# A two-layer hybrid decoder trunk: first tiles taken slice by slice, x loaded twice, single scratch rows, scans in place

## The edit

A layer's first two weight tiles (four PSUM tiles) are multiplied slice by slice, each slice behind its own event (`getw2`, `slices`); the rest waits for all slices as before. `xb` of a group's beginning has a casting DMA of its own on GpSimd's queue (`loadxb`), issued for the first group behind the first two weight tiles and after the fifth, and for the second group when the last norm of the first begins. The last norm works in place in `xa`, and `y` is gone. At the start `xa` and the tables are loaded after the first gated tile. The scratch pool has 8 single rows where it had 4 pairs; who needs two takes them together (`Take`). The recurrent layer's scan writes over its input `u`, and its scratch row is returned before the scan.

```diff
-        FP = Pool("fp", [(fp_t[i], Buf(f"fp{i}")) for i in range(NFP)])
+        FP = Pool("fp", [(fp_t[i][:, j, :], Buf(f"fp{i}_{j}")) for i in range(NFP) for j in range(2)])
...
         def init():
-            yield ths[0].xb0[6]
+            yield gate["ev"]
+            ptab_b.r["gate"] = gate["tok"]
+            ctab_b.r["gate"] = gate["tok"]
...
         def loader():
             for i in range(NG * NIT):
-                if i == 1:
-                    yield ths[0].xb0[3]
                 if i == 2:
-                    yield ths[0].xb0[5]
+                    yield from loadxb(ths[0], 0, ths[0].xb, ths[0].xbS)
+                if i == 5:
+                    yield from loadxb(ths[1], 0, ths[1].xb, ths[1].xbS)
...
+        def loadxb(th, g, exb, exbS):
+
+            ci, c0 = th.ci, th.c0
+            o = xcols(g, ci)
+            for kc in range(KC):
+                yield Dma("pool", xb_t[:, kc, c0:c0 + CN], xT_d[:, kc, o:o + CN], xb_b[ci][kc], True, 192)
+                exb[kc].on = True
+            if th.samp:
+                o = xcols(g, 2)
+                yield Dma("pool", xb_t[:, :, PG:T], xT_d[:, :, o:o + SCOL], xb_b[2], True, 96)
+                exbS.on = True
...
         def loadx(th, g, kc, exb, exa):
...
-            if g == 0 and ci == 1:
+            if g == 0:
                 yield gate["ev"]
                 xa_b[ci][kc].r["gate"] = gate["tok"]
             yield Dma("sync", xs, xT_d[:, kc, o:o + CN], xa_b[ci][kc], True, 256)
-            if kc % 2:
-                yield cp("pool", xb_t[:, kc, c0:c0 + CN], xs, (xa_b[ci][kc],), (xb_b[ci][kc],))
-            else:
-                yield act(xb_t[:, kc, c0:c0 + CN], xs, AF.Copy, (xa_b[ci][kc],), (xb_b[ci][kc],))
-            exb[kc].on = True
             yield ts("dve", xs, xs, ALPHA, None, MUL, None, (xa_b[ci][kc],), (xa_b[ci][kc],))
...
-            yt, yb = y
-            yield act(yt[:, kc, :], yt[:, kc, :], AF.Identity, (yb[kc], ptab_b), (yb[kc],), bias=lb, scale=lg)
+            yield act(z, z, AF.Identity, (zb, ptab_b), (zb,), bias=lb, scale=lg)
             o = xcols(g, ci)
-            yield Dma("sync", yT_d[:, kc, o:o + CN], yt[:, kc, :], yb[kc], False, 256, True)
+            yield Dma("sync", yT_d[:, kc, o:o + CN], z, zb, False, 256, True)
...
+            if final and g + 1 < NG:
+                sc.spawn(loadxb(th, g + 1, exb, exbS), -0.5)
...
+        def getw2(th):
+
+            one = yield from getw(th)
+            i = th.pos + 1
+            if th.ci == 1:
+                yield lambda: ths[0].pos > i
+            yield lambda: loaded[i]
+            return one, (ring_t[i % RING], ring_b[i % RING])
+
+        def slices(th, groups):
+
+            c0, xbb = th.c0, xb_b[th.ci]
+            for kc in range(KC):
+                yield th.xb[kc]
+                for out, ob, lhs, wb in groups:
+                    yield mm(out, ob, [(lhs(kc), xb_t[:, kc, c0:c0 + CN])], [wb, xbb[kc]], start=(kc == 0), stop=(kc == KC - 1))
...
         def ffn(th, idx, final, g, pre=None):
-            yield from wait_x(th)
             r = regs[ci]
+            yield th.xb[0]
             r.reset()
...
+            pair = yield from getw2(th)
+            first = []
+            groups = []
+            for j in range(2):
+                its = []
+                w3 = pair[j][0][:].rearrange("p (k c) -> p k c", k=KC)
+                for a in range(2):
+                    it = yield PS
+                    its.append(it)
+                    groups.append((it[0][:, :], it[1], lambda kc, w3=w3, a=a: w3[:, kc, a * 128:(a + 1) * 128], pair[j][1]))
+                first.append(its)
+            yield from slices(th, groups)
+            for j in range(2):
+                sc.spawn(ffn_evac(th, j, first[j][0], first[j][1], h, hb[j], ev[j]), -1)
+            yield from wait_x(th)
             for j in range(FJ):
...
         def rec_scan(th, g, F, a, ab, xc, gh, ghb, evg, evf):
-            sq, hs, fb = fp[0][:, 0, 0:n], fp[0][:, 1, 0:n], fp[1]
+            sq, fb = fp[0][:, 0:n], fp[1]
+            hs = u
...
             yield tt("dve", u, u, sq, MUL, (ub, fb), (ub,))
+            FP.put(fp)
...
             yield Op("dve", lambda e: e.tensor_tensor_scan(out=hs, data0=a, data1=u, initial=hc_t[:, F:F + 1], op0=MUL, op1=ADD),
-                     (ab, ub, hc_b[F]), (fb,), 0.1 + n * 0.0022)
+                     (ab, ub, hc_b[F]), (ub,), 0.1 + n * 0.0022)
```

More of the change, by code:

```diff
@@ L215, in put, with __init__ @@
         self.free.append(it)
+class Take:
+    def __init__(self, pool, n):
+        self.pool, self.n = pool, n
+        self.name = pool.name
 class Op:
@@ L337, in run @@
                             self.advance(s, it)
+                            moved = True
+                            break
+                    elif isinstance(r, Take):
+                        if len(r.pool.free) >= r.n:
+                            its = sorted(r.pool.free, key=lambda x: max(x[1].wt, x[1].rt))[:r.n]
+                            for it in its:
+                                r.pool.free.remove(it)
+                            self.advance(s, its)
                             moved = True
@@ L873, in loadxS @@
             yield Dma("sync", xs, xT_d[:, :, o:o + SCOL], xa_b[2], True, 128)
-            yield act(xb_t[:, :, PG:T], xs, AF.Copy, (xa_b[2],), (xb_b[2],))
-            exb.on = True
             yield ts("dve", xs, xs, ALPHA, None, MUL, None, (xa_b[2],), (xa_b[2],))
@@ L940, in out_pass, with ln_tail @@
                 sc.spawn(evacS(itS, half, zcS, th.xaS), -1)
-        def ln_tail(th, kc, idx, final, g, y, exb, exa):
+        def ln_tail(th, kc, idx, final, g, exb, exa):
             ci, c0 = th.ci, th.c0
@@ L966, in ln @@
             q = yield PS
-            fp = yield FP
-            S, vv = fp[0][:, 0, 0:CN], fp[0][:, 1, 0:CN]
-            fb = fp[1]
+            f1, f2 = yield Take(FP, 2)
+            S, vv = f1[0][:, 0:CN], f2[0][:, 0:CN]
+            Sb, fb = f1[1], f2[1]
             zs = [xa_t[:, oc, c0:c0 + CN] for oc in range(KC)]
@@ L978, in ln @@
                 if oc == 1:
-                    yield tt("pool", S, zs[0], zs[1], ADD, (zb[0], zb[1]), (fb,))
+                    yield tt("pool", S, zs[0], zs[1], ADD, (zb[0], zb[1]), (Sb,))
                 elif 1 < oc < KC - 1:
-                    yield tt("pool", S, S, zs[oc], ADD, (fb, zb[oc]), (fb,))
+                    yield tt("pool", S, S, zs[oc], ADD, (Sb, zb[oc]), (Sb,))
             p = yield PS
-            yield mm(p[0][:, :], p[1], [(onesf_t[:], S), (onesf_t[:], zs[KC - 1])], (onesf_b, fb, zb[KC - 1]))
+            yield mm(p[0][:, :], p[1], [(onesf_t[:], S), (onesf_t[:], zs[KC - 1])], (onesf_b, Sb, zb[KC - 1]))
             yield act(vv, p[0][:, :], AF.Square, (p[1],), (fb,))
@@ L988, in ln @@
             yield act(vv, vv, AF.Exp, (fb,), (fb,), scale=-0.5)
-            yield stt("dve", S, p[0][:, :], -1.0, vv, MUL, MUL, (p[1], fb), (fb,))
+            yield stt("dve", S, p[0][:, :], -1.0, vv, MUL, MUL, (p[1], fb), (Sb,))
             PS.put(p)
[L991 to L997, removed]
             left = [KC]
@@ L1001, in apply @@
                 yield tt("dve", zs[kc], zs[kc], vv, MUL, (zb[kc], fb), (zb[kc],))
[L1002 to L1005, removed]
+                yield tt("dve", zs[kc], zs[kc], S, ADD, (zb[kc], Sb), (zb[kc],))
                 left[0] -= 1
                 if left[0] == 0:
-                    FP.put(fp)
-                yield from ln_tail(th, kc, idx, final, g, y, exb, exa)
+                    FP.put(f1)
+                    FP.put(f2)
+                yield from ln_tail(th, kc, idx, final, g, exb, exa)
             for kc in range(KC):
@@ L1035, in lnS @@
             if final:
-                yield lambda: hasattr_y(th)
-                yt, yb = th.yS
-                yield tt("pool", yt, tS_t[:], Bt, ADD, (tS_b, ptab_b), (yb,))
+                yield tt("pool", z, tS_t[:], Bt, ADD, (tS_b, ptab_b), (zb,))
                 o = xcols(g, 2)
-                yield Dma("sync", yT_d[:, :, o:o + SCOL], yt, yb, False, 128, True)
-                th.yS = None
+                yield Dma("sync", yT_d[:, :, o:o + SCOL], z, zb, False, 128, True)
                 if g + 1 < NG:
@@ L1049, in lnS @@
             exa.on = True
-        def hasattr_y(th):
-            return th.yS is not None
-        ths[1].yS = None
         def begin_ln(th, idx, final, g, need):
@@ L1116, in ffn @@
                 its = []
-                for a in range(2):
+                for a in range(2 if j > 1 else 0):
                     it = yield PS
@@ L1121, in ffn @@
                              [wb] + xb_b[ci])
-                sc.spawn(ffn_evac(th, j, its[0], its[1], h, hb[j], ev[j]), -1)
+                if its:
+                    sc.spawn(ffn_evac(th, j, its[0], its[1], h, hb[j], ev[j]), -1)
                 if th.samp:
@@ L1189, in rope @@
                 p1b = p2b = its[0][1]
-            fp = yield FP
-            t1, t2, fb = fp[0][:, 0, 0:n], fp[0][:, 1, 0:n], fp[1]
```

(58 more changed lines are left out.)

## The program it belongs to

```python
def trunk(x, ...):
    for layer in range(2):
        x = layer_norm(ALPHA * x + 0.5 * swiglu(x, ffn1_w_in[layer], ffn1_w_out[layer]), ...)
        m = retention_mixer(x, ...) if layer == 0 else rglru_mixer(x, ...)
        x = layer_norm(ALPHA * x + m, ...)
        x = layer_norm(ALPHA * x + 0.5 * swiglu(x, ffn2_w_in[layer], ffn2_w_out[layer]), ...)
    return x, ...            # and the states

def rglru_mixer(...):        # core of it
    a = jnp.exp(log_a)
    u = jnp.sqrt(-jnp.expm1(2.0 * log_a)) * (i * xc)
    h_t = a_t * h_(t-1) + u_t            # scan over time
    y = (gate_br * hs) @ w_out
```

## Where the time went without the edit

| | before |
|---|---|
| median of 3 runs | 3379.06 us |
| profiled execution's own time | 3402.35 us |
| its span (slowest core) | 3400.8 us |
| spans of the 8 cores | 3366.9 to 3400.8 us |
| TensorE (PE) busy | 3110.1 us, 91% |
| VectorE (DVE) busy | 1450.9 us, 43% |
| ScalarE (ACT) busy | 1093.0 us, 32% |
| GpSimd (POOL) busy | 705.5 us, 21% |

### Profiler output for the unedited kernel

One profiled execution on the slowest core, in us unless ns is written; L12 is line 12 of the kernel. 1 busy time (PEld: TensorE's weight loads), 2 busy tenths in 40 slices (PEclk: granted clock), 3 DMA queues, 4 the chain that ended last, 5 costly groups with the idle time before them and its releaser, 6 DMA issues.

```text
span 3400.8 us, 54465 instructions; the slowest of 8 cores (3366.9 to 3400.8 us)
## 1 busy us (share of the span) xinstructions
PE 3110.1 (91%) x19104; PEld 1461.1 (43%) x19104; DVE 1450.9 (43%) x2637; ACT 1093.0 (32%) x1848; POOL 705.5 (21%) x916
## 2 busy tenths in 40 slices
PE   7999999899999976899899989998899999859996
PEld 3444344344444432344344444443344444324443
DVE  2117556631151197621321266555313313886113
ACT  2114433431131167311321144444212212663112
POOL 2022322210200234310210232222002002332011
PEclk9999999999999988899999999998999999879998
DMA  7532555434434323134544425554344343222441
GB/s 141 101 69 49 138 143 146 125 57 75 69 62 77 64 47 60 34 69 75 131 93 96 79 60 143 139 146 119 63 75 69 64 70 66 42 50 40 75 75 52
DMA packets 106955, 284.59 MB, mean 84 GB/s; under 512 B 16320, under 2 KB 16960, under 8 KB 106432
## 3 DMA queue, kind: packets, MB, share of 16 engines
q0 software_dynamic: 53280, 191.13, 33.3%
q1 hardware_dynamic: 53408, 89.98, 8.2%
HBM read 427.51 MB, written 44.65 MB: 139 GB/s over the span
## 4 chain that ended last, share of the span: by engine, by line
PE 83%; issue 5%; DVE 5%; ACT 4%; DMA 2%; POOL 0%; DVEq 0%; ACTq 0%; SPq 0%; POOLq 0%
PE ps L720 83%; DVE s_xa L755 2%; ACT s_fp L749 1%; DMA s_xa<-xT 1%; ACT s_xb L749 1%; PE ps L730 1%; ACT s_regA L749 1%; ACT s_regC L749 1%; ACT L749 1%; DMA s_regC<-sret 1%; DVE s_regB L760 0%; ACT s_regB L749 0%; DVE s_fp L1595 0%; DMA ret_s<-s_regC 0%; DVE s_regB L755 0%
## 5 line engine op out<-in xcount | busy, mean ns | idle before, releaser
L720 PE MATMUL ps<-s_xb,s_wb 128*128 128x512 bf16 (+1 forms) x10944 | 1757.9, 318 | 137.7 <-ACT s_xb L749 80.5
L720 PEld LDWEIGHTS ps<-s_xb,s_wb 128*128 128x128 bf16 x10944 | 820.3, 98 | 1055.6 <-issue 268.2
L156 POOL DMA_DIRECT2D s_wb<-wts x370 | 203.6, 551 | 1938.2 <-PE ps L720 1716.9
L749 ACT ACTIVATE s_sa<-ps 128x512 bf16<-128x512 f32 (+2 forms) x376 | 218.6, 582 | 1013.4 <-PE ps L720 1013.2
L720 PE MATMUL ps<-s_regB,s_wb 128*128 128x32 bf16 (+1 forms) x3856 | 500.7, 279 | 9.7 <-ACT s_fp L749 4.6
L720 PE MATMUL ps<-s_regA,s_wb 128*128 128x512 bf16 x1928 | 452.6, 383 | 45.0 <-DVE s_regA L755 38.8
L755 DVE TENSOR_TENSOR s_regB<-ps,s_sa 128x512 bf16<-128x512 f32 (+2 forms) x200 | 131.3, 657 | 555.6 <-PE ps L720 542.5
L720 PEld LDWEIGHTS ps<-s_regB,s_wb 128*128 128x128 bf16 x3856 | 249.9, 97 | 265.4 <-issue 30.1
L749 ACT ACTIVATE s_zq<-s_xa 128x512 bf16<-128x512 f32 x192 | 120.8, 629 | 594.0 <-DVE s_xa L760 479.9
L755 DVE TENSOR_TENSOR s_regA<-ps,s_sa 128x512 bf16<-128x512 f32 x176 | 121.7, 691 | 444.4 <-PE ps L720 430.6
L720 PEld LDWEIGHTS ps<-s_regA,s_wb 128*128 128x128 bf16 x1928 | 179.8, 98 | 250.2 <-issue 63.7
(11 more groups left out here) (115 smaller groups left out, 2067.3 us busy)
## 6 DMA issues: line engine op xcount, KB each, us to landing
s_wb<-wts POOLq DMA_DIRECT2D x354, 512.0 KB, 5.7
s_regC<-sret SPq DMA_DIRECT2D x128, 256.0 KB, 4.2
ret_s<-s_regC SPq DMA_DIRECT2D x128, 256.0 KB, 2.8
s_xa<-xT SPq DMA_DIRECT2D x32, 256.0 KB, 9.2
yT<-s_regA SPq DMA_DIRECT2D x16, 256.0 KB, 4.4
yT<-s_regB SPq DMA_DIRECT2D x16, 256.0 KB, 2.5
s_wb<-wts POOLq DMA_DIRECT2D x8, 416.0 KB, 5.1
s_regC<-rot SPq DMA_DIRECT2D x2, 1056.0 KB, 8.7
```

The costliest lines, as they stand in the source:

```text
L156: self.prog[eng].append(("o", lambda e, o=out, i=in_: e.dma_start(out=o, in_=i), d.h, 16))
L720: ins = e.matmul(out, l, r, start=(start and i == 0), stop=(stop and i == n - 1))
L749: return e.activation(out=out, in_=in_, func=func, **kw)
```

## A guess before measuring

TensorE was taken to bound the kernel, busy 3110.1 of 3400.8 us. Gains of 16 + 45 + 8 + 10 + 5 = 84 us gave 3379 - 84 = 3295 us; predicted 3298 us, range 3255 to 3345 us.

## Measured

| | before | after |
|---|---|---|
| median (each of 4 runs) | 3378.43 us | 3293.34 us |
| range of the runs | 3372.85 to 3383.19 us | 3292.65 to 3295.16 us |
| profiled execution's own time | 3402.35 us | 3292.83 us |
| its span (slowest core) | 3400.8 us | 3291.2 us |
| TensorE busy | 3110.1 us, 91% | 3056.6 us, 93% |

The account below looks back on a forecast made before the run.

Parts of the forecast that it names:

- The norms, counted at 45 us: In 15 TensorE waits for a norm's last slice, 64.5 us, four matmuls are left, not 32: about 3 us each, 45 us.
- The boundary, counted at 16 us: Between the two token groups, x of its own can be loaded early, taking away nearly all of the longest wait, 16.0 us.
- Slices that trickle in hold up the other thread: At 24 starts, held PSUM banks and TensorE's in-order queue stall other work about 5 us; about 3465 us; slower 0.06.
- The start, counted at 8 us: TensorE's first wait, 21.3 us, where weights and x share the DMA rings: 8 us of it gained.
- The end, counted at 10 us: Final norm in place: slices follow every 1.5 us instead of 4.5 us, for some four slices, 10 us gained.
- The recurrent layer, counted as a gain of 5 us: Eight single scratch rows instead of four double ones let more gates and scans run at once: 5 us gained.

## Looking back

### Why the prediction was right in sum, and which of its terms were not

The forecast was 3298 us, from a sum of five gains, 84 us (3379 less 84 is 3295); measured were 3293.34 us, 85 us faster (ratio 0.975, 0.9733 to 0.9766). **The main cause is the slices: first tiles that are multiplied slice by slice behind the norms.** The kernel before with the slices alone had a ratio of 0.9775 (0.975 to 0.98); all of the change but the slices was slower than before, 1.0102 (1.0059 to 1.0145; on the undisturbed cores 3392 to 3397 us against 3361 to 3374). That the sum came out is luck in part: one term was too small, two had the wrong sign, and one gain was not in it. TensorE's idle time by stages, core 3, in us (a stage's length less busy time, from windows of the two traces):

| what was counted | forecast gain | idle before | idle after | gain |
|---|---|---|---|---|
| the norms: retention and the two FFNs behind it, both groups | 45 | 86.0 | 34.9 | 51.1 |
| the boundary between the groups | 16 | 22.8 | 3.9 | 18.9 |
| the start | 8 | 22.3 | 26.0 | -3.7 |
| the last FFN with the end | 10 | 41.5 | 27.0 | 14.4 |
| the recurrent layer, both groups | 5 | 119.0 | 141.1 | -22.1 |
| the same matmuls in less busy time | none | | | 20.2 |

*The norms, counted at 45 us: right in mechanism, too small.* In these six stages 1833.6 us became 1770.5 (63.1 us less), and with the slices alone the same 1770.5 us. The step that failed was to price only the waits named after the last slice of x (80.5 us), at 3 us each. The same norm also showed up under other names: TensorE stood 13.43 us behind the first retention for a pass of VectorE, ahead of four small transposes, and with slices in waits of 0.2 to 2.4 us. And a hole costs twice, since TensorE's clock falls in it: the granted clock was 1.00 up to that hole, 0.50 at its end, and still 0.50 for the matmuls behind it until 660 us, 1 being the upper of the two levels of 2.4 and 1.2 GHz. The whole first retention ran at 0.96 before and 0.99 after. Over the span idle time fell by 58.7 us and the same matmuls' busy time by another 20.2, 12 of them in these six stages; that second part was not in the sum. The Trainium skill's page "TensorE: Matmul & The Clock Gate" (What's actually happening) says that the array is throttled by default and that activity releases the throttle; the trace agrees, with 0.50 behind the hole and 1.00 again from 662 us.

*The boundary, counted at 16 us: right.* TensorE's wait for x there, 15.3 us on core 3, is gone. It takes an x of its own that is loaded early, and not the slices: it is gone too with all of the change but the slices, and with the slices but x made by copies 9.2 us of waits for x are left.

*Slices that trickle in hold up the other thread, named as the strongest way to a slower time, 120 us lost: not seen.* With the first matmuls in fours behind their slices TensorE's waits for slices fell, from 80.5 to 53.3 us in the two profiles' slowest cores, and its idle time in the six stages from 86.0 to 34.9 us.

*The start, counted at 8 us: wrong sign.* TensorE did begin 7 us sooner (13.66 instead of 20.89 us), but the second thread's x, loaded early too, came late: from 43.8 us on TensorE waited 8.06 us for the last piece, the sample columns, and the first stage ended 8.6 us later (279.7 instead of 271.1). The step that failed was to count the first wait and not the loads that then stand in one another's way; from 20 to 60 us the DMA engines had no time left (a busy share of 1.08 and 1.06 in two stretches of 20 us; before the change 1.02 and 0.38). Casting loads of x of 128 KB took a median of 17.8 us to land in the first 60 us, and 5.9 us between 1500 and 1700 us, where the next group's x is loaded. The Trainium skill's page "DMA: Bandwidth & Descriptors" (Issuing engines are not separate DMA queues) says that transfers started by ScalarE, SyncE or GpSimd run on the same 16 DMA engines and interleave. The trace agrees: in the first 60 us GpSimd's queue took 74.6% of these engines' time and SyncE's 25.7%. With x made by copies again the kernel was as fast (3288 to 3292 us on the undisturbed cores, against 3286 to 3292): what x of its own gains at the boundary, 11.5 us, the start gives back, 8.2 us, with small differences elsewhere.

*The end, counted at 10 us: right.* In place, two slices of the last norm take 2.4 us, where one took 4.5 us with a store of 2 us in between. From TensorE's last matmul to the end of the span it was 34.8 us before, 34.0 with the slices alone and 25.0 with the whole change, 9.8 us less than before.

*The recurrent layer, counted as a gain of 5 us: wrong sign, and the largest miss.* Its two stages grew from 213.5 and 220.1 to 233.7 and 236.9 us, 37 us in all, of which 22 us are idle time and the rest is work of the neighbouring stages. The step that failed was to take more scratch rows as more overlap, without asking what the engine that is shared would do first. Eight rows let ten square roots (on ScalarE) and ten scans (on VectorE) of both threads go in one stretch, and the convolution that frees TensorE's PSUM tiles stands behind the scans in VectorE's order. A window of that stretch, core 3 (length, then busy us of TensorE, its weight loads, VectorE, ScalarE and GpSimd, the granted clock, DMA's share, GB/s):

```profile
1268.00:1295.00 27.00, 1.00 (x12) 0.54 (x10) 27.00 (x46) 8.31 (x14) 14.22 (x18) 0.56 0.00 1
```

and TensorE's timeline around it:

```profile
1259.22 9.79 PE L736 MATMUL ps<-s_xb,s_wb 128*128 128x512 bf16 x80
1301.56 3.77 PE L736 MATMUL ps<-s_xb,s_wb 128*128 128x512 bf16 x16 [32.56 <-DVE s_cc L792]
```

VectorE works all of the 27 us and TensorE 1 us. With this layer as before and all else changed, this wait is gone and the kernel takes 3278 us (0.9711, 0.9692 to 0.973), 15 us less than the change. The gain is smaller than the wait, since a wait of 19 us in each group for VectorE's last scans comes back in its place. Of the layer's two parts the single rows with the scan in place are the costly one. TensorE's idle time in its two stages together is 141.1 us with the change, 127.4 with only two rows and the scan out of place again, 148.2 with only its slices undone, and 121.2 with both undone: the rows cost 14 us beside the slices and 27 without them, and the slices cost 6 us beside two rows and save 7 beside single ones. Why the parts do not add up stays open; every edit makes the scheduler order all engines anew (without slices the kernel lost 105 us, with the slices alone it gained 79).

### What to carry to other kernels

Where an in-order engine waits for a whole set of slices that another engine delivers one by one, let the first products follow the slices; price the gain by the stretch and its clock, not by the wait's name alone. More scratch buffers are no gain where one engine serves both threads: look at what the larger batch will stand in front of. When a forecast's sum comes out, check its terms stage by stage; here one layer stood 22 us longer idle, unseen in the sum, and 15 us were to be had by leaving it as it was. Measure a stage by idle time as well as by length, since work moves over its edges.

### What the runs showed of the hardware that was not expected

A load on the start's path gains little when it is merely issued sooner: the first product began 7 us earlier, and the DMA engines, busy from then on, delivered a 64 KB piece of x, the sample columns, 39.0 us after its issue; the same piece of the next group landed after 6.8 us, between 1500 and 1700 us. And TensorE's clock is part of what a hole costs: with 58.7 us less idle time the same 19104 matmuls took 20.2 us less, at a mean granted clock of 0.967 against 0.959.
